# Loading the weights of the spare expert tiles from GpSimd's queue

## What was changed

The conditional loads of spare quads leave SyncE's program and go to GpSimd's, with three semaphores of their own. SyncE's program now names base quads only, and its semaphores count base quads only. GpSimd waits for the same readings of TensorE as SyncE did before it loads into a half. The next layer's operands, which GpSimd loaded before too, now stand in its program behind quad 1 and ahead of the first spare quad.

```diff
--- before.py
+++ after.py
@@ -132,7 +132,7 @@
     return (units(l) - slot + RING - 1) // RING
 
 
-PER_SLOT = unit_loads(0, 0) + QUADS
+PER_SLOT = unit_loads(0, 0) + BASE_QUADS
 assert all(unit_loads(0, s) == unit_loads(0, 0) >= unit_loads(L - 1, s) for s in range(RING))
 
 
@@ -359,6 +359,8 @@
         par_landed = signal("par_landed", 16 * 16, 16 * 16)
         ring_b_up_landed = sem("ring_b_up_landed")
         ring_b_down_landed = sem("ring_b_down_landed")
+        spare_up_landed = [sem(f"spare_up_landed{p}") for p in range(2)]
+        spare_down_landed = sem("spare_down_landed")
         gf_landed = signal("gf_landed", 16)
 
         out_stored = signal("out_stored", 6 * 16)
@@ -510,19 +512,28 @@
 
             eng.wait_ge(ring_landed[slot], (l * PER_SLOT + k) * 16)
 
+        def loaded(i):
+
+            return sum(spare(j) == spare(i) for j in range(i))
+
         def up_wait(eng, l, i, p):
 
-            if p == 0:
-                eng.wait_ge(ring_b_up_landed, (l * QUADS + i + 1) * 4 * 16)
+            if spare(i):
+                eng.wait_ge(spare_up_landed[p], (l * (QUADS - BASE_QUADS) + loaded(i) + 1) * 4 * 16)
+            elif p == 0:
+                eng.wait_ge(ring_b_up_landed, (l * BASE_QUADS + loaded(i) + 1) * 4 * 16)
             else:
                 for slot in range(4):
-                    ring_wait(eng, l, slot, unit_loads(l, slot) + i + 1)
+                    ring_wait(eng, l, slot, unit_loads(l, slot) + loaded(i) + 1)
 
         def down_wait(eng, l, i):
 
-            eng.wait_ge(ring_b_down_landed, (l * QUADS + i + 1) * 2 * 16)
-            for slot in (4, 5):
-                ring_wait(eng, l, slot, unit_loads(l, slot) + i + 1)
+            if spare(i):
+                eng.wait_ge(spare_down_landed, (l * (QUADS - BASE_QUADS) + loaded(i) + 1) * 4 * 16)
+            else:
+                eng.wait_ge(ring_b_down_landed, (l * BASE_QUADS + loaded(i) + 1) * 2 * 16)
+                for slot in (4, 5):
+                    ring_wait(eng, l, slot, unit_loads(l, slot) + loaded(i) + 1)
 
         def vectors(lay):
 
@@ -611,13 +622,6 @@
                     free(g)
                     load(g % RING, 0, 256, a["w_out"][l, :, u * 256:(u + 1) * 256])
 
-                def source(name, i, x, held):
-
-                    q = ORDER[i]
-                    if q < BASE_QUADS:
-                        return a[name][l, 4 * q + x], {}
-                    return a[name][l, sp.snap(held[x] % NE)], {"cond": held[x] < NE}
-
                 def ring_free(i, slot, freed):
                     if i == 0:
                         last = max(g for g in range(units(l)) if g % RING == slot)
@@ -625,30 +629,30 @@
                     elif slot in (0, 4):
                         sp.wait_ge(*freed)
 
-                def up_weights(i, p, held=None):
+                def up_weights(i, p):
 
                     if p == 0 and i > 0:
                         sp.wait_ge(*up_psum.at(l, 2 * i - 1))
                     for g in range(4):
-                        src, skip = source(("moe_w3", "moe_w1")[(g // 2) ^ p], i, 2 * p + g % 2, held)
+                        src = a[("moe_w3", "moe_w1")[(g // 2) ^ p]][l, 4 * ORDER[i] + 2 * p + g % 2]
                         if p == 0:
                             into, landed = ring_b, ring_b_up_landed
                         else:
                             ring_free(i, g, up_psum.at(l, 2 * i))
                             into, landed = ring, ring_landed[g]
-                        sp.dma_start(into[:, g, :], src.rearrange("(p k) n -> p (k n)", k=KT), **skip).then_inc(landed, 16)
-
-                def down_weights(i, p, held=None):
+                        sp.dma_start(into[:, g, :], src.rearrange("(p k) n -> p (k n)", k=KT)).then_inc(landed, 16)
+
+                def down_weights(i, p):
                     if p == 0 and i > 0:
                         sp.wait_ge(*down_psum.at(l, 2 * i))
                     for x in range(2):
-                        src, skip = source("moe_w2", i, 2 * p + x, held)
+                        src = a["moe_w2"][l, 4 * ORDER[i] + 2 * p + x]
                         if p == 0:
                             into, landed = ring_b, ring_b_down_landed
                         else:
                             ring_free(i, 4 + x, down_psum.at(l, 2 * i))
                             into, landed = ring, ring_landed[4 + x]
-                        sp.dma_start(into[:, 4 + x, :], src.rearrange("(p k) n -> p (k n)", k=2), **skip).then_inc(landed, 16)
+                        sp.dma_start(into[:, 4 + x, :], src.rearrange("(p k) n -> p (k n)", k=2)).then_inc(landed, 16)
 
 
                 sp.wait_ge(*mla_ready.at(l, 2))
@@ -660,16 +664,12 @@
                     ada_unit(u)
                 up_weights(0, 1)
                 down_weights(0, 1)
-                sp.wait_ge(*eid_ready.at(l, 1))
                 for i in range(1, QUADS):
-                    held = None
-                    if spare(i):
-                        v = 4 * (ORDER[i] - BASE_QUADS)
-                        held = [sp.value_load(eid[0:1, v + x:v + x + 1], min_val=0, max_val=NE) for x in range(4)]
-                    up_weights(i, 0, held)
-                    up_weights(i, 1, held)
-                    down_weights(i, 0, held)
-                    down_weights(i, 1, held)
+                    if not spare(i):
+                        up_weights(i, 0)
+                        up_weights(i, 1)
+                        down_weights(i, 0)
+                        down_weights(i, 1)
                     if i == 1 and l + 1 < L:
                         for dst, src in vectors(l + 1):
                             sp.dma_start(dst, src).then_inc(vec_landed.sem, 16)
@@ -713,10 +713,28 @@
                 pool.iota(tile[:, :], pattern=[[CAP, NE]], base=0, channel_multiplier=0,
                           allow_small_or_imprecise_dtypes=True).then_inc(iota_ready.sem, 1)
 
-                if l + 1 < L:
-                    pool.wait_ge(*up_psum.at(l, 4))
-                    for dst, src in operands(l + 1):
-                        pool.dma_start(dst, src).then_inc(par_landed.sem, 16)
+
+                pool.wait_ge(*eid_ready.at(l, 1))
+                for i in range(1, QUADS):
+                    if spare(i):
+                        v = 4 * (ORDER[i] - BASE_QUADS)
+                        held = [pool.value_load(eid[0:1, v + x:v + x + 1], min_val=0, max_val=NE) for x in range(4)]
+                        for p in range(2):
+                            pool.wait_ge(*up_psum.at(l, 2 * i - 1 + p))
+                            for g in range(4):
+                                e = held[2 * p + g % 2]
+                                src = a[("moe_w3", "moe_w1")[(g // 2) ^ p]][l, pool.snap(e % NE)]
+                                into = ring if p else ring_b
+                                pool.dma_start(into[:, g, :], src.rearrange("(p k) n -> p (k n)", k=KT), cond=e < NE).then_inc(spare_up_landed[p], 16)
+                        pool.wait_ge(*down_psum.at(l, 2 * i))
+                        for x in range(4):
+                            src = a["moe_w2"][l, pool.snap(held[x] % NE)]
+                            into = ring if x > 1 else ring_b
+                            pool.dma_start(into[:, 4 + x % 2, :], src.rearrange("(p k) n -> p (k n)", k=2), cond=held[x] < NE).then_inc(spare_down_landed, 16)
+                    if i == 1 and l + 1 < L:
+                        pool.wait_ge(*up_psum.at(l, 4))
+                        for dst, src in operands(l + 1):
+                            pool.dma_start(dst, src).then_inc(par_landed.sem, 16)
 
 
         @block.scalar
```

## The program it belongs to

```python
def hier_moe(h, p):
    gp = jax.nn.softmax((h @ p['moe_wg'] + p['moe_bg']).astype(jnp.float32), axis=-1)
    gw, gi = lax.top_k(gp, 1)
    ...
    ev, ei = lax.top_k(jax.nn.softmax(el, axis=-1), TOP_K)
    ...
    hid = jax.nn.silu(jnp.einsum('bnd,edf->bnef', h, p['moe_w1'])) * jnp.einsum('bnd,edf->bnef', h, p['moe_w3'])
    return jnp.einsum('bnef,efd->bnd', hid * gate.astype(h.dtype)[..., None], p['moe_w2'])
```

## The kernel as it stood

| what | value |
|---|---|
| median of three runs | 1065.86 us |
| the profiled execution | 1068.25 us, span 1066.2 us |
| TensorE (matmul) busy | 796.1 us, 75% |
| VectorE busy | 434.5 us, 41% |
| GpSimd busy | 36.3 us, 3% |
| main load queue (q1) | 284.39 MB, 67.8% of 16 engines' span |
| GpSimd's queue (q0) | 3.45 MB, 1.0% |
| chain that ended last | TensorE 39%, DMA 36%, VectorE 13%, SyncE's issuing 4% |

### Profiler output for the unedited kernel

How to read it: one execution, slowest core, us unless ns; L and a number is a source line. 1 busy time by engine, 2 the same in 40 slices (tenths; PEclk the granted TensorE clock), 3 DMA queues, 4 the chain that set the end, 5 groups by cost and what they waited for, 6 DMA issues and landing times.

```text
span 1066.2 us, 17503 instructions
## 1 busy us (share of the span) xinstructions
PE 796.1 (75%) x7505; PEld 536.6 (50%) x7505; DVE 434.5 (41%) x934; ACT 260.1 (24%) x488; POOL 36.3 (3%) x52
## 2 busy tenths in 40 slices
PE   4599899958664595687767998988668667576856
PEld 3388566835332363254345974677435334353524
DVE  1348985264211222141225798834714113122214
ACT  2356144132010110020115731533212001101103
POOL 4000100000300000000000001000000000000000
PEclk9699999968678898798888998998789889889968
DMA  9945746955949949948693486347094995977491
GB/s 339 334 140 207 288 161 234 401 238 205 408 157 424 420 178 424 420 171 342 273 367 100 159 311 245 116 179 302 10 423 187 421 381 234 421 292 313 183 424 68
DMA packets 73289, 290.51 MB, mean 272 GB/s; under 512 B 8650, under 2 KB 33948, under 8 KB 47868
## 3 DMA queue, kind: packets, MB, share of 16 engines
q1 hardware_dynamic: 69174, 284.39, 67.8%
q0 software_dynamic: 1504, 3.45, 1.0%
q10 hardware_dynamic: 2534, 1.56, 0.5%
HBM read 382.28 MB, written 1.47 MB: 360 GB/s over the span
## 4 chain that ended last, share of the span: by engine, by line
PE 39%; DMA 36%; DVE 13%; ACT 4%; SPq 4%; issue 2%; ACTq 0%; DVEq 0%
DMA ring<-in_moe_w 27%; PE bank L1394 13%; PE bank L1060 5%; PE bank L1445 4%; PE bank L1294 3%; DVE acc L1638 3%; SPq L639 3%; DMA ada<-in_ada_w 3%; DMA ring_b<-in_moe_w 3%; PE bank L1376 2%; DMA ring<-in_ada_w 2%; PE bank L1003 2%; PE bank L1405 1%; DMA ring<-in_w_in 1%; PE bank L1336 1%
## 5 line engine op out<-in xcount | busy, mean ns | idle before, releaser
L1861 DVE SCALAR_TENSOR_TENSOR hid<-sil,gs,bank 64x256 f32<-64x256 f32 x48 | 32.5, 676 | 323.2 <-ACT sil L944 323.2
L944 ACT ACTIVATE sil<-bank 64x256 f32<-64x256 f32 x48 | 18.1, 378 | 363.9 <-PE bank L1394 363.9
L1394 PE MATMUL bank<-ring_b,hT 128*32 128x256 f32 x768 | 60.4, 483 | 60.4 <-DMA ring_b<-in_moe_w 58.6
L1445 PE MATMUL bank<-ring_b,hidT 128*32 128x512 f32 x384 | 88.6, 603 | 12.7 <-ACT hidT L954 6.2
L1394 PE MATMUL bank<-ring,hT 128*32 128x256 f32 x768 | 60.2, 481 | 40.4 <-DMA ring<-in_moe_w 40.4
L1445 PE MATMUL bank<-ring,hidT 128*32 128x512 f32 x384 | 88.5, 603 | 0.0
L1394 PEld LDWEIGHTS bank<-ring_b,hT 128*32 128x32 f32 x768 | 31.0, 138 | 92.3 <-issue 44.0
L1394 PE MATMUL bank<-ring,xn 128*32 128x256 f32 x768 | 55.5, 452 | 28.4 <-DMA ring<-in_moe_w 28.4
L1394 PE MATMUL bank<-ring_b,xn 128*32 128x256 f32 x768 | 55.0, 450 | 26.2 <-DMA ring_b<-in_moe_w 24.7
L1394 PEld LDWEIGHTS bank<-ring,hT 128*32 128x32 f32 x768 | 34.8, 137 | 65.0 <-issue 58.2
L1638 DVE SCALAR_TENSOR_TENSOR acc<-zp,convT,acc 128x256 f32<-128x256 f32 x120 | 61.8, 556 | 1.9
(11 more groups left out here) (342 smaller groups left out, 1471.3 us busy)
## 6 DMA issues: line engine op xcount, KB each, us to landing
ring_b<-in_moe_w SPq DMA_DIRECT2D x144, 1024.0 KB
ring<-in_moe_w SPq DMA_DIRECT2D x144, 1024.0 KB
ring<-in_ada_w SPq DMA_DIRECT2D x40, 1024.0 KB
ring<-in_w_in SPq DMA_DIRECT2D x14, 1024.0 KB
ada<-in_ada_w SPq DMA_DIRECT2D x4, 2048.0 KB, 23.7
ring<-in_w_out SPq DMA_DIRECT2D x8, 1024.0 KB
wuq<-in_mla_wuq POOLq DMA_DIRECT2D x2, 768.0 KB, 9.5
ring<-in_w_in SPq DMA_DIRECT2D x2, 640.0 KB
```

Source lines behind the costliest of these rows:

```text
L944: act.activation(sil[64 * p:64 * p + 64, :], B[4 + 3 * p][64 - 64 * p:128 - 64 * p, 0:256], ACT.Silu).then_inc(sil_ready.sem, 1)
L1394: ins = pe.matmul(B[4 + 3 * p][CAP * g:CAP * g + CAP, 0:256], tokens[:, k, c:c + CAP], w[:, g, k * 256:k * 256 + 256], start=(k == 0), sto ...
L1445: ins = pe.matmul(B[5 + half][CAP * x:CAP * x + CAP, :], hidT[:, m, CAP * x:CAP * x + CAP], w[:, 4 + x % 2, m * D + half * 512:m * D + hal ...
L1861: dve.scalar_tensor_tensor(hid[rows_, i % 2, :].rearrange("s (m p) -> s p m", m=2), sil[rows_, :].rearrange("s (p m) -> s p m", m=2), gs[r ...
```

## On the chip

Change in run time: -4.5%.

The kernel after the change took 1020.44 us (median of four runs, 1016.51 to 1023.17) against 1066.68 us, a ratio of 0.9553 with a 95% interval of 0.9497 to 0.9609: 46 us faster. The profiled execution took 1016.51 us, the lowest of the four, with a span of 1014.8 us. Its mean granted clock of TensorE was 0.887, that of the other three 0.879 to 0.880, and that of the profiled execution before 0.874.

The account below looks back on a forecast made before the run. Weight transfers were taken to bound the expert stage, with a gap around each spare quad. Eight gains of 7.57 us, 60.6 us, less some 10, left 50 us and 1016 us, 8 in 10 between 1004 and 1038.

Parts of the forecast that it names:

- Transfers set the pace behind a spare quad: Expert stage: weight transfers at 424 GB/s bound the base quad behind a spare, so nearly all of 7.57 us counts.
- 7.57 us for each of eight spare quads, 60.6 us, less some 10: Next base quad's up loads start 7.57 us earlier behind each spare quad; 60.6 us, about 50 after deductions.
- About 3 us instead of 7.57 at the first spare quad of layer 0: Layer 0's first spare quad has tiles to load while GpSimd still issues operands; it gains perhaps 3 us.
- Skipped loads signalled late on GpSimd, a microsecond or so each: Spare's second half: late signals of skipped loads may hold the two products behind it by a microsecond or so.
- the route on which the kernel would have become slower: Rival: GpSimd's skipped loads signal over 15 us after issue, each bubble grows 2 us, about 1082 us; slower: 0.05.
- 1016 us, between 1004 and 1038: Whole kernel: forecast time 1016 us, 8 in 10 between 1004 and 1038 us; faster by over 0.3%: 0.92.

## Afterwards

### Why the prediction was right

The main cause, shown from both sides: in the kernel before, SyncE's program issued the skipped loads of a spare quad in its order, the last of them behind a wait for the base quad's down product, and the next base quad's up loads, which need no such wait, stood behind it. They were issued 11.23 us after the start of the spare's up product, and 3.72 us after the change, at one spare quad of eight, and seven of them gained 6.6 to 8.7 us each. With SyncE still issuing every load, and only the spare's down loads moved behind those up loads, the ratio was 0.9538, that of the change itself 0.9553; with the change kept and that wait put back into SyncE's program it was 1.0019. That GpSimd issues the loads is therefore not what gained the time; the change gained because those loads no longer stood ahead of the others in one program.

- **Transfers set the pace behind a spare quad, so an earlier start of the next up loads counts nearly in full.** Right where the spare's loads are skipped. Behind the gap the DMA engines run at 423 GB/s as before at 424, and the loads that start 7.51 us earlier bring the next base quad forward by 6.6 to 8.7 us at seven of the eight spare quads. The transfers' rate did not rise.
- **7.57 us for each of eight spare quads, 60.6 us, less some 10.** Right in size: 51.65 us over the seven with skipped loads, 7.4 us each.
- **About 3 us instead of 7.57 at the first spare quad of layer 0, which has tiles to load.** Mis-sized: it lost 2.05 us. The prediction named GpSimd's operand loads, and they are one reason. Its six filled loads stand in GpSimd's program behind sixteen operand loads, which wait for quad 1's second up product; so its up loads are issued from 291.79 us, where SyncE had begun at 272.83, and its up product begins at 304.62 instead of 300.88. With the operands moved behind the second spare quad this stretch was 12.3 us shorter, of which 5.7 us were lost again where the operands then travelled. The other reason the prediction did not have: the filled down loads, 2 MB, now travel beside or behind the next base quad's 8 MB, and TensorE needs them first; it waited 13.53 us for them in the chain. With SyncE's loads merely reordered, and no operands ahead of them, this spare quad lost 2.9 us as well, although the next up loads started 7.5 us earlier.
- **Skipped loads signalled late on GpSimd, a microsecond or so each.** Wrong, and cheaper than feared: a skipped load there occupies GpSimd for 0.04 us, and the spare's second up product begins at 387.10 us, right behind the first and 6.2 us after the last of its skipped loads was issued. So the route on which the kernel would have become slower, signals over 15 us late, was not there. This and the point above nearly cancel: taken off were about 10 us, needed were 60.6 - 51.4 = 9.2 us in the profiled executions. The mechanism was foreseen; that the total came out so close is in part luck.
- **1016 us, between 1004 and 1038.** The median is 1020.44, inside the range; the profiled executions differ by 51.4 us, the medians by 46.

The Trainium skill says in "DMA: Bandwidth & Descriptors", section "Issuing engines are not separate DMA queues", that transfers started by different engines run on the same 16 DMA engines, and that starting them from several only saves the time that a sequencer needs to start them. The trace agrees on the first half: from 319 to 333 us, where loads of both queues are under way, the engines moved 426 GB/s in all, against 424 with one queue. It does not agree on the second half. With the wait put back, GpSimd still issuing the spare loads, the next up loads started only 0.6 us sooner than before, and that is what the saved issuing time was worth at one spare quad; the other 7 us were a wait that stood in the issuing program ahead of loads that did not need it. The measurement decides, and as the reordered program of SyncE shows, a second issuer is not even needed for it.

### What to carry to other kernels

A load that is skipped still holds its place in the issuing program, with its waits (7 us at each of seven places here); look at what stands behind those waits, and which buffer the later loads really need. Before giving loads to another engine, try to reorder them on the one they have: here it gave the same time within the intervals (ratios of 0.9538 and 0.9553). Ask also what happens where the load is not skipped: the one filled spare quad lost 2 to 3 us either way, because loads that TensorE needs first came behind or beside 8 MB that it needs later. And where the second engine already issues other loads, read its order too, for a filled load then stands behind them.

### What the runs showed of the hardware

- A conditional load that is skipped is nearly free on GpSimd: 0.04 us, and the four of a half take about 1 us (379.95 to 380.95 us). A small operand load takes about 0.5 us there, `wuq` 0.74, a filled 1 MB load 0.54.
- Loads of two queues are served side by side, not in order of age: from 319 to 333 us GpSimd's queue moved 2.10 MB and SyncE's 3.87 MB, although SyncE's had been issued first. 2 MB issued on GpSimd's queue from 318.41 us, while up to 8 MB issued earlier were under way on SyncE's, let the spare's down product begin at 333.01 us, 14.6 us later; with all on SyncE's queue the same 2 MB, issued from 316.08 us behind the 8 MB, let it begin at 336.51, 20.4 us later. The Trainium skill states in "DMA: Bandwidth & Descriptors", section "SWDGE vs HWDGE vs iDMA", that DMAs generated by GpSimd and those of SyncE feed different internal queues of a DMA engine, which it serves in turn; the numbers above fit that, and no run here shows how finely it alternates.
